# An S5 stage with one scan per group, tables and adaLN strips moved, and ten V pages given homes of their own, in a decoder step on eight cores

### What is the reference?

```python
mag = jnp.exp(lr * dt)
ar, ai = mag * jnp.cos(li * dt), mag * jnp.sin(li * dt)
bu_re = jnp.einsum('btgn,gpn->btgp', uf, bb_re)
bu_im = jnp.einsum('btgn,gpn->btgp', uf, bb_im)
A_re, A_im, H_re, H_im = lax.associative_scan(_complex_affine_combine, (a_re, a_im, bu_re, bu_im), axis=1)
y = (einsum(hr, s5_c_re) - einsum(hi, s5_c_im) + s5_d * uf)
y = jax.nn.gelu(y).reshape(B_, T, D_B)
out = y * jax.nn.sigmoid(y @ W['s5_w_glu'] + W['s5_b_glu'])
# layer 1, samples: scores against k_past of 16 pages, softmax difference, then
jnp.einsum('bhqk,bkhd->bqhd', a[..., :P], v_past)
```

### What does the change do?

- Scans: only one component of the state, G1, is rotated and scanned. The partner is made by TensorE: `pair_up(q)` multiplies a signed permutation, made on POOL, with each half of G1 as its scans end, and VectorE reads it from PSUM. ABy goes: `turn_y` is a matmul of ABx with the permutation.
- `toeplitz` writes 32 rows a product, on four column groups, 8 products a group as before; `turn_inputs(0)` stands behind `toeplitz(0)`.
- Tables: `rotations` 0 to 2, `output_powers(0)` and `input_powers(0)` are made during the u projection, `rotations(3)` in batch 0; `input_powers(q+1)` goes behind `h_states(q)`.
- u units 0, 1 and 2 go into RWKV's last mean, var and gate steps (each half begins with its sample unit), the shift transposes behind unit 4, the c rows from unit 6, five adaLN strips at units 5, 7, 12, 14, 16, the sample turn at 15. The S5 rows are loaded before RWKV's end.
- The last three adaLN strips (items 45 to 47) go from batch 3 to behind GLU tiles 1, 2 and 3. The stream order becomes u half 0, adaLN 40 and 41, u half 1, adaLN 42 to 47.
- V pages 6 to 15 go into buffers that are dead by then (6 to 10 from the end of the V projection, 11 to 15 from the last turned probabilities); pages 0 to 5 use the ring. V is consumed in the order 6 to 10, 0 to 5, 11 to 15. Each `AT_OUT[1]` load waits only for the pages in its own slot.

The diff, cut to its core:

```diff
 AT_IN = ADA_FIRST
-AT_U = AT_IN + 1 + 2 * N_PAIR + ADA_S5[0] - ADA_FIRST
-AT_ADA_S5 = AT_U + 2
-AT_GLU = AT_ADA_S5 + len(ADA_S5)
+AT_U0 = AT_IN + 1 + 2 * N_PAIR + ADA_S5[0] - ADA_FIRST
+AT_U = (AT_U0, AT_U0 + 3)
+AT_ADA_S5 = [AT_U0 + 1, AT_U0 + 2] + [AT_U0 + 4 + i for i in range(len(ADA_S5) - 2)]
+AT_GLU = AT_ADA_S5[-1] + 1
 AT_OUT = [AT_GLU + 1, None]
...
-    items += dense(w_in, 0, 1792, 2) + [ada[n] for n in ADA_S5] + [[(w["s5_w_glu"], 0, 512)]]
+    u, late = dense(w_in, 0, 1792, 2), [ada[n] for n in ADA_S5]
+    items += [u[0], *late[:2], u[1], *late[2:], [(w["s5_w_glu"], 0, 512)]]
...
+U_ORDER = [(half, q) for half in range(2) for q in (L8, *range(L8))]
+U_IN_POST = {"mean": 0, "var": 1, "gate": 2}
+U_COPY_IN_POST = {"var": 0, "exp": 1}
+U_SHIFT, U_CROW, U_ADA, U_US = 4, 6, (5, 7, 12, 14, 16), 15
...
+V_RING, V_EARLY, V_LATE = range(6), range(6, 11), range(11, N_PAGES)
+def page_home(n):
+    p = n % N_PAGES
+    return p % 8 if n < N_PAGES or p in V_RING else p + 2
...
+        y1, y2, y3 = (self.yT[:, i, 0:1024].rearrange("p (g c) -> p g c", g=8) for i in (1, 2, 3))
+        sin0 = self.sT[:, 0:1024].rearrange("p (g c) -> p g c", g=8)
+        self.turns = [(cos0, sin0), (y1, y2), (y3, sin2), (cos0, sin0)]
...
+        self.page_homes = [self.kout[:, 0, :], self.kout[:, 1, :], self.kown.rearrange("p k t -> p (k t)")[:, 0:D],
+                           r.take(D), self.vown, *(self.hbuf[:, i * D:i * D + D] for i in range(5))]
...
     def page(self, n):
-        return self.ring[:, (n % 8) // 2, (n % 2) * 1024:(n % 2) * 1024 + 1024]
+        home = page_home(n)
+        if home < 8:
+            return self.ring[:, home // 2, home % 2 * 1024:home % 2 * 1024 + 1024]
+        return self.page_homes[home - 8]
...
-                if n == AT_OUT[1]:
-                    sp.wait_ge(*when("pages_done"))
+                if AT_OUT[1] <= n < AT_OUT[1] + 4:
+                    s = slot_of(n)
+                    sp.wait_ge(*when("page_used", N_PAGES + 2 * s + 1 if s < 3 else N_PAGES - 1))
...
+        pool.wait_ge(*when("lwa_made", N_PAIR - 1, 5))
+        for h in range(2):
+            dma(m.s5rows[0:32, 0, 64 * h:64 * h + 64], a["s5_lam_re"], ("s5_rows_in",))
+            dma(m.s5rows[0:32, 1, 64 * h:64 * h + 64], a["s5_lam_im"], ("s5_rows_in",))
+        dma(m.c["LOGDT"], a["s5_log_dt"].rearrange("(o g) -> o g", o=1).to_broadcast([P, N_G]), ("s5_rows_in",))
+        dma(m.s5rows[0:32, 2, :].rearrange("p (j n) -> p j n", n=G_CH),
+            a["s5_d"].unsqueeze(1).to_broadcast([32, L8, G_CH]), ("s5_rows_in",))
...
-        pool.wait_ge(*when("u_copied", U_UNITS - 1))
+        pool.wait_ge(*when("u_copied", U_HALF))
...
         pool.wait_ge(*when("page_rows"))
-        for kind, cache in enumerate(("cache_k", "cache_v")):
-            for p in range(N_PAGES):
-                n = kind * N_PAGES + p
-                if n < 8:
-                    pool.wait_ge(*when("weights_used", SPLIT_END + n // 2))
-                else:
-                    pool.wait_ge(*when("page_used", n - 8))
-                pool.indirect_dma_start(m.page(n), None, a[cache].rearrange("n t h d -> (n t) (h d)"),
-                                        bass.IndirectOffsetOnAxis(ap=m.rowidx[:, p:p + 1], axis=0)) \
-                    .then_inc(*sig(f"page{n % 8}", ("page_in", n), by=16))
+        def page(n):
+            cache = a[("cache_k", "cache_v")[n // N_PAGES]].rearrange("n t h d -> (n t) (h d)")
+            pool.indirect_dma_start(m.page(n), None, cache,
+                                    bass.IndirectOffsetOnAxis(ap=m.rowidx[:, n % N_PAGES:n % N_PAGES + 1], axis=0)) \
+                .then_inc(*sig(f"page_{page_home(n)}", ("page_in", n), by=16))
+        for p in range(8):
+            pool.wait_ge(*when("weights_used", SPLIT_END + p // 2))
+            page(p)
+        pool.wait_ge(*when("k_out"))
+        pool.wait_ge(*when("k_turned"))
+        pool.wait_ge(*when("v_done", 35))
+        for p in V_EARLY:
+            page(N_PAGES + p)
+        for p in range(8, N_PAGES):
+            pool.wait_ge(*when("page_used", p - 8))
+            page(p)
+        for p in V_RING:
+            pool.wait_ge(*when("page_used", 8 + p))
+            page(N_PAGES + p)
+        pool.wait_ge(*when("pt_turned", H_C - 1))
+        for p in V_LATE:
+            page(N_PAGES + p)
...
+        def u_unit(i):
+            half, q = U_ORDER[i]
+            n = AT_U[half]
+            if i % U_HALF == 0:
+                pe.wait_ge(*when("weights_in", n))
+            if i >= 4:
+                pe.wait_ge(*when("u_copied", i - 4))
+            if q < 8:
+                out, cols = banks[:, i % 4, 0:256], slice(q, TP, L8)
+            else:
+                out, cols = banks[0:NS, i % 4, 0:256], slice(TP, T)
+            for k in range(KT):
+                last = mm(out, m.hT[:, k, cols], m.wblock(n)[:, k, :], k == 0, k == KT - 1)
+            last.then_inc(*sig("pe", ("u_done", i), *([("weights_used", n)] if i % U_HALF == U_HALF - 1 else [])))
...
+            if post and post[0] == N_HALF - 1 and post[1] in U_IN_POST:
+                u_unit(U_IN_POST[post[1]])
+        pe.wait_ge(*when("s5_rows_in"))
+        pe.wait_ge(*when("mod_biased", ada_batch(N_PAIR - 1)[-1]))
+        for r in range(3):
+            last = tr(banks[:, 6, r * 32:r * 32 + 32], m.s5rows[0:32, r, :])
+        last.then_inc(*sig("pe", ("s5_turned",)))
...
+        for i in range(len(U_IN_POST), U_UNITS):
+            u_unit(i)
+            if i == U_SHIFT:
+                pe.wait_ge(*when("rwkv_done"))
+                pe.wait_ge(*when("states_copied"))
+                pe.wait_ge(*when("angles"))
+                for k in range(ZT):
+                    last = tr(banks[0:ND, 4 + k // 4, (k % 4) * P:(k % 4) * P + P], m.lastz[:, k, :])
+                last.then_inc(*sig("pe", ("shift_turned",)))
+            if U_CROW <= i < U_CROW + 10:
+                k = i - U_CROW
+                pe.wait_ge(*when("crow_in", k))
+                pe.wait_ge(*(when("crow_copied", k - 2) if k >= 2 else when("shout_ready")))
+                n_rows = P if k < 8 else N_G
+                tr(banks[:, 4 + k % 2, 0:n_rows], m.rows2[0:n_rows, k % 4, :]).then_inc(*sig("pe", ("crow_turned", k)))
+            if i - 1 in U_ADA:
+                n = ADA_S5[U_ADA.index(i - 1)]
+                strip_turn(n, 6 + n % 2)
+            if i in U_ADA:
+                n = ADA_S5[U_ADA.index(i)]
+                pe.wait_ge(*when("weights_in", at_ada(n)))
+                pe.wait_ge(*(when("mod_biased", n - 2) if n - 2 in ADA_S5 else when("shout_ready")))
+                strip_sums(n, 6 + n % 2)
+            if i == U_US:
+                pe.wait_ge(*when("us_in"))
+                pe.wait_ge(*when("crow_copied", 9))
+                for g in range(N_G):
+                    us = m.UsA[:, g, :, :].rearrange("p j n -> p (j n)")
+                    mm(banks[0:64, 4, g:g + 1], us, m.ident[0:NB, 0:NB])
+                    last = mm(banks[64:128, 4, N_G + g:N_G + g + 1], us, m.ident[0:NB, 0:NB])
+                last.then_inc(*sig("pe", ("us_turned",)))
...
                   used=AT_GLU if ft == 3 else None)
+            if ft:
+                n = ADA_S5[ADA_S5_FIRST + ft - 1]
+                pe.wait_ge(*when("weights_in", at_ada(n)))
+                pe.wait_ge(*(when("mod_biased", n - 1) if ft > 1 else when("sfin_rows", 1)))
+                strip_sums(n, 7)
+                strip_turn(n, 7)
...
+        pe.wait_ge(*(when("rotated", q - 1) if q else when("u_copied", U_UNITS - 1)))
...
-            pe.wait_ge(*when("by_used", q - 1))
+        pe.wait_ge(*(when("by_used", q - 1) if q else when("us_saved")))
...
-            for j in range(L8):
-                last = mm(banks[:, 4 + gg // 4, (gg % 4) * P:(gg % 4) * P + P],
-                          m.BBp[:, gg, 7 - j:15 - j, :].rearrange("p j n -> p (j n)"),
-                          m.CAp[:, gg, 7 - j:15 - j, :].rearrange("p j n -> p (j n)"), j == 0, j == L8 - 1)
+            for odd in range(2):
+                for pair in range(4):
+                    j, rows = 2 * pair + odd, slice(32 * pair, 32 * pair + 32)
+                    last = mm(banks[rows, 4 + gg // 4, (gg % 4) * P:(gg % 4) * P + P],
+                              m.BBp[:, gg, 1 - odd:3 - odd, :].rearrange("p j n -> p (j n)"),
+                              m.CAp[:, gg, 7 - j:15 - j, :].rearrange("p j n -> p (j n)"), not odd, bool(odd))
         last.then_inc(*sig("pe", ("toeplitz", q)))
...
+        pe.wait_ge(*when("input_powers", q))
+        pe.wait_ge(*(when("h_states", q - 1) if q else when("mod_biased", ADA_S5[ADA_S5_FIRST - 1])))
...
+        if q == 0:
+            pe.wait_ge(*when("perm_made"))
+        for gg in range(8):
+            last = mm(banks[:, 6 + gg // 4, (gg % 4) * P:(gg % 4) * P + P],
+                      m.ABx[:, gg, :, :].rearrange("p j n -> p (j n)"), m.perm)
+        last.then_inc(*sig("pe", ("ety_turned", q)))
...
+    def pair_up(q):
+        for half in range(2):
```

(73 more changed lines are left out.)

167 lines of the change are left out of this document (54 added, 113 removed).

### Where does the old version spend its time?

How to read it: one execution, slowest core, us unless ns; L and a number is a source line. 1 busy time by engine, 2 the same in 40 slices (tenths; PEclk the granted TensorE clock), 3 DMA queues, 4 the chain that set the end, 5 groups by cost and what they waited for, 6 DMA issues and landing times.

```text
span 2568.8 us, 45458 instructions; the slowest of 8 cores (2548.2 to 2568.8 us)
## 1 busy us (share of the span) xinstructions
PE 2243.1 (87%) x19549; PEld 1929.2 (75%) x19549; DVE 1210.7 (47%) x2263; ACT 714.7 (28%) x1282; POOL 71.2 (3%) x128
## 2 busy tenths in 40 slices
PE   4889998888888888689799999999999799867696
PEld 2555665656666786569799999999999798745696
DVE  3225554556652678733445445455455710162311
ACT  3433442434432212131521121111212611141101
POOL 1000000000002100000000000000000000003000
PEclk8798898989887978889899999999999899988798
DMA  7310210303332300111111101111111011215694
GB/s 236 104 33 18 74 36 18 108 18 117 100 102 49 88 33 1 33 67 66 33 50 36 64 33 50 50 34 66 33 50 50 17 34 33 90 51 197 194 278 135
DMA packets 150284, 185.08 MB, mean 72 GB/s; under 512 B 4426, under 2 KB 138961, under 8 KB 149828
## 3 DMA queue, kind: packets, MB, share of 16 engines
q1 hardware_dynamic: 142568, 161.54, 20.1%
q0 software_dynamic: 6624, 19.99, 2.4%
q10 hardware_dynamic: 892, 0.65, 0.1%
HBM read 176.01 MB, written 6.14 MB: 71 GB/s over the span
## 4 chain that ended last, share of the span: by engine, by line
PE 74%; DVE 14%; ACT 6%; issue 3%; DMA 2%; ACTq 0%; POOL 0%; SPq 0%; DVEq 0%; another core or an unknown queue 0%; POOLq 0%
PE banks L832 71%; PE banks L836 3%; DVE x_buffer L1705 3%; DVE work L1699 2%; DVE mix_buffer L1699 2%; DVE w_lo L1699 1%; DMA weight_ring<-in_w_ada 1%; ACT work L2589 1%; DVE h_buffer L1699 1%; ACT L2589 1%; ACT x_buffer L2589 1%; DVE work L1705 1%; ACT work L2592 1%; ACT h_buffer L2589 1%; DMA weight_ring<-in_diff_w_qkv 1%
## 5 line engine op out<-in xcount | busy, mean ns | idle before, releaser
L1705 DVE SCALAR_TENSOR_TENSOR x_buffer<-banks,modT,x_buffer 128x684 f32<-128x684 f32 (+2 forms) x408 | 234.5, 575 | 135.9 <-PE banks L832 124.2
L832 PE MATMUL banks<-h_hi,w_hi 128*128 128x342 f32 (+1 forms) x1152 | 246.7, 323 | 22.4 <-DVE h_lo L1699 19.6
L832 PE MATMUL banks<-h_lo,w_hi 128*128 128x342 f32 (+1 forms) x1152 | 246.0, 322 | 0.0
L832 PE MATMUL banks<-h_hi,w_lo 128*128 128x342 f32 (+1 forms) x1152 | 245.9, 322 | 0.0
L832 PE MATMUL banks<-h_buffer,weight_ring 128*128 128x342 f32 (+1 forms) x672 | 233.2, 482 | 13.6 <-ACT h_buffer L2589 7.4
L832 PE MATMUL banks<-work 64*64 64x64 f32 (+7 forms) x3152 | 209.1, 262 | 31.8 <-ACT x_buffer L2589 7.6
L1699 DVE TENSOR_TENSOR work<-work 128x64 f32<-128x64 f32 (+6 forms) x183 | 102.3, 559 | 269.3 <-ACT work L2589 264.1
L832 PEld LDWEIGHTS banks<-h_hi,w_hi 128*128 128x128 f32 x1152 | 195.4, 190 | 25.7 <-issue 25.7
L832 PEld LDWEIGHTS banks<-work 64*64 64x64 f32 (+6 forms) x3152 | 144.6, 144 | 86.4 <-issue 31.9
L832 PEld LDWEIGHTS banks<-h_hi,w_lo 128*128 128x128 f32 x1152 | 195.7, 190 | 0.0
L832 PEld LDWEIGHTS banks<-h_lo,w_hi 128*128 128x128 f32 x1152 | 195.4, 190 | 0.0
(11 more groups left out here) (290 smaller groups left out, 3432.0 us busy)
## 6 DMA issues: line engine op xcount, KB each, us to landing
weight_ring<-in_w_ada SPq DMA_DIRECT2D x48, 1024.0 KB, 6.2
weight_ring<-in_w_up SPq DMA_DIRECT2D x32, 1024.0 KB, 6.0
weight_ring<-in_w_down SPq DMA_DIRECT2D x32, 1024.0 KB, 5.1
weight_ring<-in_diff_w_qkv SPq DMA_DIRECT2D x12, 1024.0 KB, 5.0
weight_ring<-in_w_out SPq DMA_DIRECT2D x8, 1024.0 KB, 8.8
weight_ring<-in_w_in_ab SPq DMA_DIRECT2D x12, 512.0 KB, 6.4
x_spill<-x_buffer SPq DMA_DIRECT2D x1, 4112.0 KB, 22.0
x_buffer<-x_spill SPq DMA_DIRECT2D x1, 4112.0 KB, 14.6
```

The source lines that it names most:

```text
L832: return nc.tensor.matmul(out, lhsT, rhs, start=start, stop=stop)
L1705: do(v.scalar_tensor_tensor(out=out, in0=x, scalar=s, in1=y, op0=o1, op1=o2), *steps)
```

### How fast was the old version?

| | us |
|---|---|
| median of three runs | 2572.53 (2571.22 to 2641.77) |
| profiled execution | 2570.54 |
| its span on the slowest core (6) | 2568.8 |
| spans of the eight cores | 2548.2 to 2568.8 |
| TensorE busy, slowest core | 2243.1 (87%) |
| VectorE busy | 1210.7 (47%) |
| ScalarE busy | 714.7 (28%) |
| mean granted TensorE clock, slowest core | 0.921 of full speed |

### What happened to the run time?

The edit saved 1.3% of the run time.

| | before | after |
|---|---|---|
| median of the runs, us | 2574.15 (2571.22 to 2641.77) | 2547.36 (2526.75 to 2704.15) |
| profiled execution, us | 2570.54 | 2545.02 |
| its slowest core | core 6, 2568.8 | core 1, 2543.3 |
| ratio, 95% interval | | 0.9869 (0.9835 to 0.9903) |

By the ratio the change makes the kernel 1.3% faster, some 34 us; it was forecast at 48.5 and 2522. The measured median lies in the range of 2500 to 2550, near its upper end, and the verdict is "same" at 2%. The ratio leaves executions out in which the cores of one die ran at a clear loss of clock throughout.

A forecast was written before the change was run, and what follows sets the result against it. TensorE was taken as the bound (74% of the chain), with the S5 batches a VectorE-TensorE loop. Gains 68.7 to GLU, minus 23.4 in GLU, plus 3.5 for V pages make 48.8: 2570.5 to 2522 us, range 2500 to 2550.

The forecast's parts named there:

- Tail and u projection: RWKV's tail to the first Toeplitz: three u units move into the tail, 17.9 us between projection and Toeplitz, Toeplitz at 888.1.
- the gain of 10.8: In RWKV's tail: u unit 3 starts at about 810.2 us instead of about 821.
- Toeplitz and the first batch: First S5 batch: 32-wide Toeplitz takes 5.1 us (bounds 5.1 to 14.6), h_states(0) at 919.2 against 959.9.
- The period: S5 batches: the bound passes to outputs, gelu, turns and copies, left; 34.9 us a batch, GLU 68.7 us earlier.
- GLU: GLU to first output projection: strips behind the tiles delay the w_out load and its split; loss 23.4 us, bounds 21 and 29.
- Rival (a), a lower clock in the batches: TensorE's clock stays at its lower level through the S5 batches: 51 us more, 2573 us; chance 0.12, a third at full price.
- V pages: Page stage: ten V pages in dead buffers land ahead of V; gain 3.5 us, bounds 2.6 and 9.
- "From there to the page stage TensorE is busy nearly always and nothing is changed": From GLU's start to the page stage: TensorE nearly always busy, nothing changed.
- "are past before K page 8": Page stage: the waits the change adds on POOL are over before K page 8 and the late V pages are due.
- The forecast's own case: Whole kernel: gain 48.8 us, 2522 us, own range 2510 to 2536; chance 0.66 with the rival that V pages do nothing.
- "same" with 0.54: Verdict chance: no change a measurement can tell at 2% (2521.1 us) 0.54, faster 0.44, slower 0.02.

The follow-up runs named there:

- the gate: Changed kernel with the last three adaLN strips back in batch 3, late V pages issued only once the last K page is scored: 0.9685 of the kernel before.
- scans_twice: Changed kernel with each VectorE scan done once more, 16 a batch instead of 8: batches 163.0 us for 144.1; no ratio on record.

### Why was the forecast right and where it missed?

- **Tail and u projection**: near in sum. Unit 3 starts 16.5 us after the mean sum, forecast 18.1; the sample turn, shift transposes and strips fit without a wait. But the gain of 10.8 was put down to the units alone; half of it belongs to the shift transposes.
- **Toeplitz and the first batch**: right in kind, a little better than forecast. The first Toeplitz takes 3.7 us for 5.1, and h_states(0) comes at 909.3 for 919.2, of which 5.5 is the earlier start of this core. The Trainium skill, TensorEngine Tiling (Array Packing), Key Properties, says that a change of tiling mode drains TensorE. If it does so here, the drain lies inside the measured figures: in each batch 64 narrow records between full-width ones take 1.96 us, where the cache pages' rate gives 2.6.
- **The period**: right. Left to left takes 38, 36 and 35 us, forecast 34.9; from h_states(0) to h_states(3) it is 109.9, forecast 106, and the faster first batch covers the difference. The path had been named rightly: outputs, gelu, turns, left, scans. That VectorE's share shrinks by 19 us was true and mattered less than it sounded, since 7.3 of it lay in slack by then.
- **GLU**: right, and the term that nobody would see in the diff. Forecast 23.4 us given back, 23.3 measured over the cores, with the cause confirmed from both sides.
- **Rival (a), a lower clock in the batches**: didn't happen; the three full ones show 0.87 to 0.95, with gaps of 1.4 to 3 us between their steps. The last batch shows 0.73, and GLU with its stop of 15.85 us 0.79. The Trainium skill, TensorE: Matmul & The Clock Gate, Why this matters for your kernels, says that idle gaps between matmul bursts bring the clock back to its half rate; the last batch and GLU agree.
- **V pages**: the term that was mis-sized. "I take 3.5, near the waits" measured 12.2 on the slowest cores and 11 to 12 over all, beyond even the upper bound of 9. TensorE goes through the 17 pages in 10.1 us, where it took 20.1: besides the 2.6 us of DMA waits, ten gaps of 0.3 to 0.4 us that the profile calls "issue", 3.4 in all, are gone.
- **"From there to the page stage TensorE is busy nearly always and nothing is changed", and POOL's waits "are past before K page 8"**: the step that failed. The waits were past as it said, but what the change adds to the queues was priced at nothing. The late pages, packed behind the ring's, cost some 5 us around the K pages on the long die (42 to 37 with the gate), of the 8.3 that the slowest cores show. The layer-1 MLP takes 3 us more in the mean over the cores (136.3 for 133.4); which part of the change does it isn't shown.
- **The metric is the slowest of eight cores**: the clock of 0.81 took 10 us in the output projection from four cores and none from the others, so the slowest pays for what the median doesn't. In the mean over the cores of the two profiles the gain is 33.1 us (2557.9 to 2524.8), on the slowest 25.5. The forecast had no term for such a loss on some of the cores.

That the median fell into the range of 2500 to 2550 is in part luck. The forecast's own case was 2510 to 2536, and 2547 lies outside it; the room up to 2550 was left for rivals of which none came. A V term 8.7 us too small and a start that came 5.5 us earlier on this core covered 14 of the missing 36 us.

The chance was put on "same" with 0.54 because the forecast lay at the 2% line; the losses moved the result clear of that line.

### What carries over to other kernels?

When work moves out of a stage, look at what its resource releases: a strip moved by one stage held a ring slot, the slot held a load, and the load held a cast that stood first in a list, a stop of 16 us in all; moving the split by two steps in two engines' lists gave it back. Price a new buffer for loads by the stretch in which those loads now fly, not only by the one in which they are used. And undo a change part by part: of this one, taking the column groups away cost 40 us, putting the tables back nothing. Read all eight cores before you blame a change for a slower stage: the loss of 10 us in the output projection was on some of them only, and turned up in other runs in other stages.

### What did the runs show of the hardware?

- The same 401 TensorE records take 37, 42 or 50 us on one die of the chip, by how many page gathers are asked for meanwhile, and some 35 on the other (33 to 36, but 36.5 and 39.3 on two cores of scans_twice). The long die was cores 0 to 3 in the first two sets of runs and cores 4 to 7 on the two chips of the others. With the gathers' queue at 100% of the DMA engines, three engines stop together, TensorE for 4 to 6 us.
- A granted clock of 0.81, between the levels of 1.2 and 2.4 GHz, can hold through a dense stage: 106.7 us for 96.7 and 156 for 134, at full occupation of TensorE. It shows on both cores of a neighbouring pair (0 and 1, 2 and 3, 4 and 5, 6 and 7), on one such pair or on two at a time, in seven of thirteen profiles and in stages from near the program's start to its end.
- 64 matmuls on 32 columns take 1.96 us, on 128 columns 7.3, and 128 of them 3.70 and 14.54: four column groups give a factor of 3.7 to 3.9.
